# Gated encoder block on 8 cores: three of the first input transfers issued on ScalarE's queue instead of SyncE's

### Which function is being tuned?

```python
def rmsnorm(x, g):
    y = x * lax.rsqrt(jnp.mean(x * x, axis=-1, keepdims=True) + EPS)
    return y * g

hn = rmsnorm(h, norm_mix[l])                    # h: (1, 1024, 1024)
proj = hn @ w_in[l]
(gq, gk, gv, gg, ga, sq, sk, sv, gate_a, gate_b) = jnp.split(proj, split_at, axis=-1)
y_gla = gla_branch(gq, gk, gv, gg, ga, ...) @ w_branch_gla[l]
y_swa = swa_branch(sq, sk, sv, ...) @ w_branch_swa[l]
merged = sigmoid(gate_a) * y_gla + sigmoid(gate_b) * y_swa
h = h + merged @ w_out[l]
hm = rmsnorm(h, norm_mlp[l])
h = h + jnp.square(relu(hm @ w_up[l])) @ w_down[l]
```

### What was edited?

Slice 1 of the first piece of weights and both halves of x1 (128, 256 and 256 KB) are issued by ScalarE, as its first instructions, ahead of the load of its activation table. SyncE skips them and goes on with the transfers of x2. Tiles, semaphores and sizes stay.

```diff
                 if QUEUE[n] == ("x", 0):
                     sp.dma_start(raw_piece(n)[:, HALF:], early_block(1)).then_inc(raw_in[raw_slot(n)], 16)
                     continue
+                if QUEUE[n] == ("x", 1):
+                    continue
                 if kind == "x" and i < HALVED:
...
+            at, n = RAW_OF_SLICE[1], x_at(1)
+            act.dma_start(raw_piece(w_at(0))[:, at:at + SLICE], early_block(2)).then_inc(w0_in[1], 16)
+            act.dma_start(raw_piece(n)[:, 0:HALF], early_block(3)).then_inc(x_half_in[1], 16)
+            act.dma_start(raw_piece(n)[:, HALF:], early_block(4)).then_inc(raw_in[raw_slot(n)], 16)
             a.preload_act_table_set(LN_EXP)
```

### What did one profiled run look like?

How to read it: one execution, slowest core, us unless ns; L and a number is a source line. 1 busy time by engine, 2 the same in 40 slices (tenths; PEclk the granted TensorE clock), 3 DMA queues, 4 the chain that set the end, 5 groups by cost and what they waited for, 6 DMA issues and landing times.

```text
span 332.4 us, 4503 instructions; the slowest of 8 cores (331.6 to 332.4 us)
## 1 busy us (share of the span) xinstructions
PE 327.2 (98%) x1652; PEld 268.2 (81%) x1652; DVE 275.5 (83%) x327; ACT 245.7 (74%) x337; POOL 1.4 (0%) x10
## 2 busy tenths in 40 slices
PE   8999999999999999999999999999999999999996
PEld 8677887887888888889988866887778788888885
DVE  2699799989895665668849978989999998898893
ACT  4897489958675455423799978877898888788870
POOL 1000000000000000000000000000000000000000
PEclk9999999999999999999999999999999999999999
DMA  7995896063989746469979999999999999998001
GB/s 186 310 337 198 249 316 187 2 181 95 310 283 303 228 147 204 155 188 297 290 227 294 334 346 336 343 316 339 338 336 329 333 303 346 342 339 286 4 0 63
DMA packets 24357, 83.29 MB, mean 251 GB/s; under 512 B 2704, under 2 KB 3600, under 8 KB 24336
## 3 DMA queue, kind: packets, MB, share of 16 engines
q1 hardware_dynamic: 23616, 81.57, 76.4%
q10 hardware_dynamic: 720, 1.44, 1.3%
HBM read 82.48 MB, written 0.52 MB: 250 GB/s over the span
## 4 chain that ended last, share of the span: by engine, by line
PE 83%; DVE 11%; DMA 3%; issue 1%; SPq 1%; ACT 1%; DVEq 0%
PE ps L1117 24%; PE ps L1119 24%; PE ps L1118 23%; DVE w_lo L827 4%; PE ps L1198 3%; DMA cols_and_raw<-xt 3%; DVE t_e L908 1%; PE ps L1405 1%; DVE t_b L897 1%; PE ps L1395 1%; PE ps L1147 1%; PE ps L1428 1%; DVE k_raw L834 1%; PE ps L1171 1%; DVE t_e L919 1%
## 5 line engine op out<-in xcount | busy, mean ns | idle before, releaser
L577 ACT ACTIVATE w_hi<-cols_and_raw 128x1024 fp32r<-128x1024 f32 (+1 forms) x49 | 51.3, 1053 | 15.2 <-PE ps L1119 15.1
L827 DVE TENSOR_TENSOR w_lo<-cols_and_raw,w_hi 128x1024 fp32r<-128x1024 f32 (+1 forms) x49 | 57.9, 1214 | 2.4 <-ACT w_hi L577 2.4
L827 DVE TENSOR_TENSOR w_lo<-w_more,w_hi 128x1024 fp32r<-128x1024 f32 x38 | 44.6, 1219 | 0.2 <-ACT w_hi L577 0.2
L577 ACT ACTIVATE w_hi<-w_more 128x1024 fp32r<-128x1024 f32 x38 | 39.5, 1059 | 7.0 <-PE ps L1119 7.0
L1117 PE MATMUL ps<-w_hi,xo_hi 128*128 128x512 f32 x88 | 35.2, 399 | 0.0
L1118 PE MATMUL ps<-w_lo,xo_hi 128*128 128x512 f32 x88 | 34.3, 390 | 0.0
L1119 PE MATMUL ps<-w_hi,xo_lo 128*128 128x512 f32 x88 | 34.3, 390 | 0.0
L827 DVE TENSOR_TENSOR w_lo<-w_extra,w_hi 128x1024 fp32r<-128x1024 f32 (+1 forms) x27 | 32.0, 1200 | 2.1 <-ACT w_hi L577 2.1
L577 ACT ACTIVATE w_hi<-w_extra 128x1024 fp32r<-128x1024 f32 (+1 forms) x27 | 27.8, 1039 | 5.4 <-PE ps L1119 5.3
L827 DVE TENSOR_TENSOR w_lo<-w_gt,w_hi 128x1024 fp32r<-128x1024 f32 x25 | 29.3, 1219 | 0.1
L577 ACT ACTIVATE w_hi<-w_gt 128x1024 fp32r<-128x1024 f32 x25 | 25.9, 1056 | 3.2 <-PE ps L1119 3.1
(11 more groups left out here) (248 smaller groups left out, 724.3 us busy)
## 6 DMA issues: line engine op xcount, KB each, us to landing
cols_and_raw<-wt SPq DMA_DIRECT2D x47, 512.0 KB, 8.7
w_more<-wt SPq DMA_DIRECT2D x38, 512.0 KB, 15.1
w_gt<-wt SPq DMA_DIRECT2D x25, 512.0 KB, 15.1
w_extra<-wt SPq DMA_DIRECT2D x23, 512.0 KB, 7.7
w_gates<-wt SPq DMA_DIRECT2D x6, 512.0 KB, 6.6
w_extra<-xh SPq DMA_DIRECT2D x4, 448.0 KB, 5.5
cols_and_raw<-early SPq DMA_DIRECT2D x5, 256.0 KB, 6.5
cols_and_raw<-xh SPq DMA_DIRECT2D x2, 448.0 KB, 6.2
```

What stands on the lines that cost most here:

```text
L577: a.activation(w_hi[:, m % SLOTS, 0:size], raw_piece(n, size), ACT.Copy).then_inc(hi_done, 1)
L827: v.tensor_tensor(w_lo[:, s, 0:size], raw_piece(w_at(m), size), w_hi[:, s, 0:size].bitcast(F32), ALU.subtract).then_inc(lo_done, 1)
```

### How long did it take before?

| | before |
|---|---|
| time, median of 3 runs | 334.73 us (334.11 to 335.03) |
| time of the profiled execution | 334.23 us |
| its span, slowest core | 332.4 us |
| spans of the 8 cores | 331.6 to 332.4 us |
| granted TensorE clock | 1.0 (0.999 on one core) |
| TensorE busy | 327.2 us (98%) |
| VectorE busy | 275.5 us (83%) |
| ScalarE busy | 245.7 us (74%) |
| queue of SyncE: data | 81.57 MB, 76.4% of the 16 engines' time |

### What happened to the run time?

The edit cost 0.63% of the run time.

The changed kernel takes 336.45 us (median of 7, 335.91 to 338.04) against 334.73 us: ratio 1.0063, 95% interval 1.0049 to 1.0076. It is slower by 0.6%. The kernel before was timed again beside each group of experiments, with medians of 334.39 us beside the first four, 334.87 beside the two with 64 KB and 335.05 beside the last three; each ratio is to the one beside it.

The account below looks back on a forecast made before the run. The prediction took TensorE as the chain nearly throughout (83%) behind block 4, held up before it by x's fourth block. From 334.7 us, 0.52 gained and 0.2 lost to a late start gave 334.4 us, range 333.4 to 335.6.

Parts of the forecast that it names:

- x's fourth block (x3) is issued earlier, which gains about 0.5 us: SyncE's queue: issue about 1.4 us earlier, landing 0.3 to 0.6 us earlier; TensorE reaches block 4 at 18.27 at the earliest.
- The start of TensorE slips by about 0.5 us: Kernel front: the moved 640 KB share the DMA engines with the first block, so TensorE may start about 0.5 us later.
- the sum: Whole kernel: 334.7 - 0.52 + 0.2 = 334.4 us, from block 4 reached earlier and part lost to a late start.
- The way to the other side that the forecast named: Kernel front: all 640 KB delay the first block 2.2 us, TensorE comes about 1.2 late, 335.9; slower by over 0.3%: 0.18.
- TensorE's own waits of 0.96 us take up the slip: TensorE ahead of blocks 3 and 4: gaps of 0.44 and 0.52 us, together 0.96, absorb the later start.
- ScalarE pays nothing for the issues: ScalarE at the start: issues end near 2.2 us, the table load near 3.5, before its first input at 4.56.
- A shift at TensorE's fifth block lasts to the end: Behind block 4: TensorE is the chain nearly throughout (83%), so the shift lasts to the end.

Follow-up runs that it names:

- the first four: Changed kernel with 16 constant matmuls (335.70 us) or table load first (335.88); kernel before with 6 constant matmuls (335.0) or only the weight slice on ScalarE's queue (335.83).
- the last three: Kernel before with 256 KB of later weights issued first by ScalarE (336.59 us) or second by SyncE (335.88), or 512 KB of weights second by SyncE (336.54).

### Why was the prediction wrong?

The main cause of the measured 0.6%: with load on ScalarE's queue from the start, one core of each pair gets its first inputs late, and the time is that of the slowest core. x comes in eight blocks of features, x0 to x7, which TensorE works through in turn. On the late cores the very first transfer (first weight slice, parameters, first half of x0) lands about 2 us later (6.0 instead of 3.7 us from issue to landing on the slowest core), and TensorE starts its first block at 7.8 to 8.1 us instead of 5.2 to 6.7; the second half of x1, one of the moved transfers, is taken up at 10.6 to 11.4 us instead of 8.2 to 9.4. With 256 KB that are wanted much later, issued first on ScalarE's queue instead of behind the last block, the kernel took 336.59 us (ratio 1.0058); with the same 256 KB issued second on SyncE's queue it took 335.88 (1.0023), and the first transfer was on time on all cores.

The records of the single DMA packets show how the two runs differ. Issued second on SyncE's queue, the packets behind the first transfer started at 3.03 to 3.47 us, and at most 110 KB of them were through when its last packet was (3.5 to 4.0 us). Issued on ScalarE's queue, the packets of the 256 KB started at 2.2 to 2.8 us, among those of the first transfer, and 226 to 250 KB of them were through when its last packet was (4.4 to 6.4 us).

- **x's fourth block (x3) is issued earlier, which gains about 0.5 us: borne out on half of the cores.** The four cores that were on time issued it at 3.63 to 3.89 us instead of 4.93 to 5.15, reached TensorE's fifth block at 17.95 to 18.20 us (before: 17.77 to 18.79) and ended at 331.5 to 331.7 us, against 331.6 to 332.4 before. On the slowest core SyncE's issues took up to 0.76 us each instead of 0.43, and x3 was issued at 4.38 instead of 4.96: 0.58 us earlier, not 1.4. The gain does not count, as the other core of each pair sets the time.
- **The start of TensorE slips by about 0.5 us: this step failed.** The forecast took the two queues as sharing one rate, and every core as the same. Measured, the slip was none on four cores and about 2 us on four. The size does not go by the bytes: the change with only its 128 KB slice on ScalarE's queue, a fifth of the moved data, still took 335.83 us, with the first transfer as late on four cores as in the full change; 64 KB of other data there cost nothing that could be measured (ratio 1.0005).
- **The moved transfers themselves have no term in the sum.** The second half of x1 was issued at 1.67 us instead of 2.59 and still landed at 10.56 on the late core that kept its clock. From there ScalarE worked without a pause to the high part of x3, VectorE followed, and TensorE waited 0.52 us for it ahead of its fifth block, at 19.73. The chain of waits of all four late cores runs through this transfer when the clock does not fall (below).
- **The way to the other side that the forecast named, all 640 KB ahead of the first block and 335.9 us, was near in time and wrong in its reason.** Its 2.2 us of lateness is what was measured, but 128 KB bring it too. The view of one core, on which the forecast rests, could not show that the pairs would split.
- **TensorE's own waits of 0.96 us take up the slip: too small, and not the whole path.** From 5.86 to 18.79 us TensorE did four blocks that take 2.72 us each without waits, so about 2.0 us were spare; 0.96 was only what the view lists as idle. With only the 128 KB slice on ScalarE's queue a core that kept its clock started at 8.26 us, reached the fifth block at 19.24 and ended at 332.7, 0.3 us above the slowest core of before. The late core of the full change that kept its clock, started at 8.05, ended at 333.3, for the transfer in the point above.
- **The clock was missing from the sum.** TensorE idled 1.65 us ahead of the first block and 0.57 us within it on the slowest core, and the granted clock then fell to 0.50 (1.2 of 2.4 GHz); block 0 took 5.10 us, that idle time included, where the next took 2.73. TensorE runs 12 matmuls on a constant before its first block; with 16 of them and nothing else changed, no core lost its clock, and the changed kernel took 335.70 us (ratio 1.0039 instead of 1.0063). So the clock is about 0.8 us of the loss and lateness about 1.3 us, sizes that are rough, as the intervals of the two ratios overlap slightly. With the clock kept, the chain of all four late cores ran through the second half of x1, landed at 10.42 to 11.19 us, and no longer through the first transfer.
- **ScalarE pays nothing for the issues: right.** Its table load ended at 3.43 us, and its first input came at 6.79.
- **A shift at TensorE's fifth block lasts to the end: right.** It started 2.45 us later and the span grew by 2.3 us.

The Trainium skill says on its page "DMA: Bandwidth & Descriptors", section "Issuing engines are not separate DMA queues", that transfers from several engines run on the same 16 DMA engines and interleave, and that issuing from several at once saves only the issue time. The traces agree that there was nothing to win but issue time. The same page, section "Queues, rings and completion order", has each DMA engine take its queues in turn, packet by packet. That fits a first transfer that is held back by a second queue but not by what stands behind it in its own queue (first high part at 4.05 to 4.68 us with 512 KB behind it); that 128 KB cost as much as 640 KB does not follow from it.

What stays open is why the loss falls on one core of a pair, and in such a step: nothing that shows at 64 KB, all of the lateness at 128. Part of the step is a tail. Each transfer raises its semaphore 16 times. On the four late cores of the full change 14 of the first transfer's 16 had come by 5.25 to 5.57 us and the last at 6.58 to 6.85; with the 128 KB alone it was 5.50 to 5.87 and 6.70 to 7.20; in the kernel before, the last came at most 0.5 us behind the fourteenth. Why the last one or two lag is not shown. Rows of 512 bytes and of 1 KB differ between the two sizes as well, and whether a second queue fed later than 0.8 us would do the same harm was not tested.

### What carries over to other kernels?

Keep the transfer that the whole kernel waits for at the head of one queue, and give the second queue no large transfer beside it (128 KB did the harm here, 64 KB did none that showed): issuing three transfers from a second engine saved about 0.45 us an issue, and the first transfer then landed about 2 us later on half of the cores. What stood behind it in its own queue, up to 512 KB, did not delay it, but delayed the transfers behind: the high part of x0's second half started at 7.8 to 8.7 us instead of 5.3 to 6.5. A transfer that is issued earlier need not land earlier, so follow the moved ones too. In a program on all cores, look at every core's trace before and after, as an average or the one slowest core hides that each pair splits, and give TensorE enough constant work to reach the latest plausible landing of its first data.

### What did the runs show of the hardware that was not expected?

**One core of each pair pays.** In all 28 pairs of the seven executions of the changed kernel one core took 331.3 to 332.8 us and the other 333.2 to 336.2. In the profiled execution the late core moved 195 to 234 GB/s from 3 to 6 us, its partner 306 to 329; the two together, 524 to 557, moved more than before (439 to 488). The Trainium skill has on its page "HBM Reference", section "Specifications (TRN2)", that the two cores of a pair share the bandwidth of one memory domain, which fits that it is pairs that split. In these runs the two shares were far from equal at the start.

**The late core is the one whose record starts last before its program.** The traces' time stamps show how long before its first instruction each core's own record begins, in us (the late cores' in brackets):

```
                                   core 0    1        2       3       4       5       6        7
the changed kernel                 6341.7   [12.4]   4627.5  [12.1]  [12.6]  2245.7  6412.9   [12.0]
its table load ahead of its issues [12.7]   77.5     [12.4]  2798.2  [12.3]  3316.2  [12.5]   3644.9
the slice alone on ScalarE         [12.9]   5340.6   [12.6]  3125.7  16737.1 [12.3]  6313.1   [12.3]
256 KB of later data on ScalarE    [12.4]   1203.3   3093.7  [12.1]  [12.4]  682.6   18755.1  [12.4]
```

In each pair it is the core with the 12 us, and so it is in the changed kernel with 16 constant matmuls. This is what was seen together, not a cause shown. The kernel before has the same order in small: its cores with 12 us got their first input at 4.42 to 5.53 us, the others at 3.94 to 4.25. What the partner does meanwhile the traces do not show.

**The fall of the clock is not certain.** On cores 1, 3 and 7 of the changed kernel it came after 1.6 to 2.2 us of idle time, on core 4 not after 1.5; with 6 constant matmuls in the kernel before, idle for 1.1 to 2.0 us, it came on one core of eight. Over the seven executions of the changed kernel it shows on 20 of the 28 late cores. Wherever it came, the stretches show 1.00 or 0.50 and mixtures of these two over time. The Trainium skill, "TensorE: Matmul & The Clock Gate", section "What's actually happening", says that a gate sets the clock to one of two levels by how busy TensorE has been; the rows agree with the two levels.
